# Four conditioning tiles moved into the first block's down stage, and the first block mixed behind 20 instead of 26 gate-up units

## The diff under test

Vector 3's four tiles (12 to 15) load and are multiplied between 0.2 and 0.95 of the first block's down stage. In the second block's gate-up stage only vector 4's four tiles and the folding of the Fourier input weights stay, between 0.1 and 0.7 of the first run of units. That run has 20 units instead of 26, so 24 instead of 18 are left for the side work behind the mixing projections, and the normalization's rows are placed between 0.5 and 0.85 of it instead of 0.72 and 0.9.

```diff
+K1, NA, NB = 20, 0.5, 0.85
...
-                bg1 += spread(norm_steps(prev, pslot, l, 1, n2, "mix")[1:], 0.72 if late else 0.2, 0.9 if late else 0.8)
+                bg1 += spread(norm_steps(prev, pslot, l, 1, n2, "mix")[1:], NA if late else 0.2, NB if late else 0.8)
...
                 if late:
-                    bg1 += spread(mod_steps(0, 3, 5) + [lambda: fold_in(0)], 0.05, 0.7)
-                k1 = 26 if late else min(18, len(units) - 10)
+                    bg1 += spread(mod_steps(0, 4, 5) + [lambda: fold_in(0)], 0.1, 0.7)
+                k1 = K1 if late else min(18, len(units) - 10)
...
             bgd = []
+            if l == 0 and i == 0:
+                bgd += spread(mod_steps(0, 3, 4), 0.2, 0.95)
```

## What the kernel has to compute

```
mod = adaln(c, w_mod[l], b_mod[l])       # silu(c) @ w_mod + b -> (B, 1, 9, D)
mod_c = adaln(c_ctx, w_mod[l], b_mod[l])
h = ffn_sublayer(h, mod, 0, norm_g[l, 0], ffn_w_gu[l, 0], ffn_w_down[l, 0])
hc = ffn_sublayer(hc, mod_c, 0, norm_g[l, 0], ffn_w_gu[l, 0], ffn_w_down[l, 0])
# mix_in: n = rmsnorm(h, g) * (1 + mod[..., 4, :]) + mod[..., 3, :];  z = n @ w_in
# ffn_sublayer: h + 0.5 * gate * ((silu(gt) * up) @ w_down),  gt, up = split(n @ w_gu)
h = mix_out(h, mod, y_lru, ga, u, v, f, gmlp_ws[l], gmlp_bs[l], w_out[l])
h = ffn_sublayer(h, mod, 6, norm_g[l, 2], ffn_w_gu[l, 1], ffn_w_down[l, 1])
```

## Baseline

| what | us |
|---|---|
| measured, median of 3 | 4910.33 (4906.3 to 4914.26) |
| the profiled execution's own time | 4903.81 |
| its span, slowest core | 4902.3 |
| TensorE busy | 4670.2 (95%) |
| VectorE busy | 1979.3 (40%) |
| ScalarE busy | 1876.2 (38%) |
| GpSimd busy | 1008.1 (21%) |

### Profiler output for the unedited kernel

How to read it: one execution, slowest core, us unless ns; L and a number is a source line. 1 busy time by engine, 2 the same in 40 slices (tenths; PEclk the granted TensorE clock), 3 DMA queues, 4 the chain that set the end, 5 groups by cost and what they waited for, 6 DMA issues and landing times.

```text
span 4902.3 us, 83457 instructions; the slowest of 8 cores (4872.5 to 4902.3 us)
## 1 busy us (share of the span) xinstructions
PE 4670.2 (95%) x28826; PEld 2731.4 (56%) x28993; DVE 1979.3 (40%) x3009; ACT 1876.2 (38%) x2860; POOL 1008.1 (21%) x955
## 2 busy tenths in 40 slices
PE   6988899999979999999999999999998899999998
PEld 3554556555446666665546655566655345556554
DVE  2325343534464433423222353434346443443422
ACT  2224433434475332322122263534347643342421
POOL 1413121303112111211121130312111132131220
PEclk9999999999999999999999999999999999999999
DMA  9987777888666867878575565656566654444534
GB/s 187 170 189 180 194 188 196 207 197 205 197 183 196 226 171 200 202 180 209 164 219 143 167 182 170 190 166 177 164 194 200 199 183 147 163 136 159 168 109 154
DMA packets 328821, 886.62 MB, mean 181 GB/s; under 512 B 36190, under 2 KB 99550, under 8 KB 327006
## 3 DMA queue, kind: packets, MB, share of 16 engines
q1 hardware_dynamic: 283630, 734.71, 47.5%
q0 software_dynamic: 44784, 146.56, 19.2%
HBM read 885.80 MB, written 200.07 MB: 222 GB/s over the span
## 4 chain that ended last, share of the span: by engine, by line
PE 82%; DMA 5%; DVE 4%; ACT 4%; issue 3%; POOL 0%; SPq 0%; DVEq 0%; ACTq 0%; POOLq 0%
PE ps L1733 23%; PE ps L1738 23%; PE ps L1751 22%; PE ps L1762 6%; PE ps L1786 4%; PE ps L1772 2%; DVE arena L2191 1%; DMA arena<-wgu_h 1%; DMA xc_d<-arena 1%; DVE arena L2185 1%; ACT L2010 1%; DMA wgu_s<-arena 1%; DVE arena L2073 1%; DMA hf_d<-arena 1%; ACT arena L2010 1%
## 5 line engine op out<-in xcount | busy, mean ns | idle before, releaser
L1733 PE MATMUL ps<-arena 128*128 128x384 bf16 (+2 forms) x7460 | 1424.8, 333 | 53.9 <-ACT arena L1920 29.9
L1738 PE MATMUL ps<-arena 128*128 128x384 bf16 (+2 forms) x7518 | 1428.3, 333 | 12.3 <-DVE arena L2064 11.0
L1751 PE MATMUL ps<-arena 128*128 128x384 bf16 (+2 forms) x7528 | 1306.8, 333 | 16.4 <-DVE arena L2073 8.8
L2064 DVE TENSOR_TENSOR arena<-arena,ps 128x384 bf16<-128x384 bf16 (+2 forms) x946 | 533.9, 569 | 1764.9 <-PE ps L1738 1314.0
L1733 PEld LDWEIGHTS ps<-arena 128*128 128x128 bf16 x7528 | 731.7, 98 | 585.3 <-issue 70.4
L1751 PEld LDWEIGHTS ps<-arena 128*128 128x128 bf16 x7568 | 740.6, 98 | 555.7 <-issue 25.7
L1738 PEld LDWEIGHTS ps<-arena 128*128 128x128 bf16 x7528 | 738.0, 98 | 553.1 <-issue 28.0
L1920 ACT ACTIVATE arena<-ps 128x384 bf16<-128x384 f32 (+2 forms) x946 | 467.6, 500 | 1372.5 <-PE ps L1733 1323.5
L2299 POOL TENSOR_TENSOR arena<-arena 128x768 f32<-128x768 f32 (+3 forms) x270 | 477.4, 1768 | 1616.9 <-ACT arena L1932 1595.2
L1932 ACT ACTIVATE arena<-arena 128x768 f32<-128x768 f32 (+4 forms) x344 | 268.5, 782 | 847.0 <-DVE arena L2073 476.8
L2073 DVE SCALAR_TENSOR_TENSOR arena<-ps,arena 128x384 f32<-128x384 f32 (+2 forms) x344 | 216.9, 631 | 585.9 <-PE ps L1751 585.5
(11 more groups left out here) (121 smaller groups left out, 2681.3 us busy)
## 6 DMA issues: line engine op xcount, KB each, us to landing
arena<-wgu_s SPq DMA_DIRECT2D x495, 512.0 KB, 5.1
arena<-wdn_s SPq DMA_DIRECT2D x352, 352.0 KB, 4.2
arena<-wmod_h POOLq DMA_DIRECT2D x72, 512.0 KB, 9.1
hT<-arena SPq DMA_DIRECT2D x48, 768.0 KB, 7.8
arena<-hT SPq DMA_DIRECT2D x96, 384.0 KB, 6.3
arena<-win_s SPq DMA_DIRECT2D x66, 512.0 KB, 5.0
wgu_s<-wgu_h POOLq DMA_DIRECT2D x66, 512.0 KB, 8.1
arena<-xc_d SPq DMA_DIRECT2D x64, 384.0 KB, 6.9
```

The lines of the kernel that those rows point to most:

```text
L1733: mm = e.matmul(M.PS[s["b0"]][:, 0:n], ap[:, kc * 256:kc * 256 + 128], x[:, kc, off:off + n], start=(kc == 0), stop=(kc == KC - 1))
L1738: mm = e.matmul(M.PS[s["b1"]][:, 0:n], ap[:, kc * 256 + 128:kc * 256 + 256], x[:, kc, off:off + n], start=(kc == 0), stop=(kc == KC - 1))
L1751: mm = e.matmul(ps[:, 0:n], ap[:, jj * 128:jj * 128 + 128], M.hid[:, j, off:off + n], start=(j == 0), stop=(j == JC - 1))
L2064: e.tensor_tensor(M.hid[:, s["j"], off:off + n], M.sg[s["q"]][:, 0:n], M.PS[s["b1"]][:, 0:n], ALU.mult).then_inc(S["hid"], 1)
```

## Forecast, written ahead of the run

TensorE sets the end almost everywhere, so only its shorter waits in about 230 us of the early part count: 3 (loads) + 1 (norm's rows) + 6 (side work) = 10 us, 4910.3 to 4900 us, range 4889 to 4914.

## Measured

About level: a run takes 0.32% less time than it did.

The changed kernel takes 0.9968 of the time of the kernel before (95% interval 0.9958 to 0.9979): 15.7 us less of 4910.3, so 4894.6 us. The profiled execution took 4894.32 us, its slowest core 4892.8 us, against 4903.81 and 4902.3.

What follows compares the result with a forecast made beforehand.

Steps and rivals of the forecast that it cites:

- the step on the loads: Second block's gate-up stage: moving four tiles, about 21 us against some 10 us of room, saves 3 us of 11.
- The feared stall: First block's down stage: the four casts overrun it, 21 us against 10 us of room, and TensorE waits 11 us.
- The norm's rows: Before the mixing: the first block's normalization gets more time between rows; the 1.94 us wait for its last row goes, 1 us.
- The side work behind the projections: After the mix: 24 units instead of 18 hide the same side work; 6 us of 11.7 us of bank waits go.
- The strongest way to slower: Down stage stalls TensorE 11 us, the 8.46 us wait stays, 6 us won later: near 4921 us; slower 0.13.
- a long wait costs a slower clock behind it: Second block's gate-up stage: after the 8.46 us wait, matmuls take 2.72 and 2.77 us instead of 1.46, adding 2.6 us.

## Looking back

### Why the prediction was wrong in the size of the gain, and in one step

The time forecast was 4900 us, 10 us less than before; measured were 15.7 us less, at 0.9968 of before. The direction held, the size was a third too small, and the step on the loads was wrong in its reasoning.

**The main cause of the gain, and the failed step.** The main cause is that TensorE no longer waits, 6.5 to 9.0 us on every core, for a weight tile whose ring buffer was still being written back. With the move alone, the first down stage and the 26 gate-up units together took 134.7 us (63.1 + 71.6) instead of 146.3: 11.6 us less, the largest part of the measured gain, and TensorE waited for no DMA in the 26 units on any core. The forecast set 21 us of loading for the four tiles against 10 us of room of the DMA engines in the first down stage, concluded that the move could not fit, and counted 3 us. This step failed in two ways.

First, the cost was too high. It divided the 1.05 MB that a tile is in float32 by the 202 GB/s of the profile, but the profile counts such a tile with the 512 KB that land in bf16:

```profile
arena<-wmod_h POOLq DMA_DIRECT2D x72, 512.0 KB, 9.1
```

By their share times its length, the DMA engines were busy for 45.2 us of the down stage before, 58.9 with the move alone and 57.8 with the change (means over the cores): by this estimate 12.6 to 13.7 us for the four tiles, not 21. The room of the whole stage was 12.3 us of its 57.5, where the 10 us came from 40 us of it. So the tiles nearly fitted. The feared stall was 2.2 us of waits, beside 1.6 us of moved matmuls (four times 0.41), in a stage that grew by 4.7 us.

Secondly, it read an 8.46 us wait beside a DMA share of 1.04 as a lack of room. The chain shows that the load itself took 6.09 us and was held up by the 22.45 us write-back of the tile that had been in the buffer (16.3 to 22.5 us over the cores, with 6.1 to 12.1 for the load behind it). With the write-backs of two gate-up tiles put off by a block, and no load moved, the 26 units took 79.2 instead of 88.8 us while the DMA share was still 0.99. Two things made the four tiles costly there. They slowed the write-back: with seven eighths of their bytes taken away it landed in 4.5 to 6.7 us and the long wait was gone on all cores, though the tiles kept their places in the ring. And each holds one of seven buffers and gives TensorE only 0.41 us of work, so four among the gate-up tiles shorten the time in which a write-back has to land: with them moved out, the buffer is needed again 29.7 instead of 22.7 us into the stage. This second part is worked out from the timelines; no run shows it by itself.

The write-back goes out on SyncE's queue while the casts come in on GpSimd's. The Trainium skill ("DMA: Bandwidth & Descriptors", section "Queues, rings and completion order") says that each DMA engine takes turns between the queues it has work for, packet by packet. The runs agree as far as they go: with the four tiles' casts cut to an eighth, the write-back landed in 4.5 to 6.7 us instead of 16.3 to 22.5.

**Part of it was given back.** With 20 units before the mixing instead of 26, the remaining conditioning tiles and the fold of the Fourier weights fall into a shorter stretch. The 20 units took 63.2 us, where the 26 of the move alone, less six units of 2.6 us, make 56.0: 7.2 us lost, on the slowest core as 2.09 us for a conditioning tile, 3.42 us for ScalarE's copies of the fold, and a stretch at a lower clock. The 3.42 us come from the norm's rows, placed earlier in the same stretch: with them back in its last quarter this wait was 0.68 us. That did not win the time back, as the waits for ScalarE's reading of the gate bank grew from 1.0 to 2.9 us and the 20 units still took 62.8: it is ScalarE that the shorter stretch crowds. Over both stages the change keeps 5.3 of the 11.6 us (62.2 + 78.8 against 146.3). That the forecast had 3 us there is luck: a near number from a wrong argument.

**The norm's rows.** Forecast: 1 us, for a wait of 1.94 us. The projections got 2.3 us shorter (38.8 to 36.5). With the rows put back to the last quarter of the 20 units the projections took 42.5 us: in a shorter run the earlier start of the rows is worth 6.0 us there, and 3.9 us over all, since 1.5 us come back later and 0.4 in the 20 units.

**The side work behind the projections.** Forecast: 6 us, from 24 units instead of 18 under the same convolution, gating and squares. Measured: 6.9 us (69.8 against 62.9 for the same 18 units). That thinner side work frees TensorE was right: with the side work pressed into the first three quarters of the 24 units they took 83.7 instead of 78.5 us. But the relief was not shared as forecast, 6 of 11.7 us from both banks: the waits for VectorE's reading of the up bank went from 4.0 us to none, those for ScalarE's reading of the gate bank stayed (7.3 and 7.7 us). All of TensorE's idle time in this stretch fell from 15.3 to 9.9 us (means over the cores), and the rest of the 6.9 us is matmul time.

**The two parts together.** Over the five stages from the first down stage to the second, the moved tiles alone gave 11.1 us, the 20 units alone 3.4, the whole change 15.2. With the eight tiles left in place, the shorter run made the 20 units 75.0 us long, with a write-back of 23.96 us ahead of TensorE on one core, and the projections 42.1 us. The tiles' move is what most of the gain rests on; the new split together with the earlier rows of the norm adds 4.1 us to it. The split without these rows adds nothing that can be seen: with the tiles moved, 20 units and the rows late the five stages took 317.3 us, against 317.5 with the tiles moved alone.

**The strongest way to slower**, a down stage that stalls for 11 us while the long wait stays, did not come: the down stage grew by 4.7 us and the wait was gone. Its time was also off by its own terms: 11 us and 2.6 us of lower clock more, 6 us less, make 4918 and not 4921.

**Clock.** That a long wait costs a slower clock behind it was counted at 2.6 us, and holds: in the changed kernel eight matmuls behind the 3.42 us wait took 2.76 us instead of 1.46, about the lower of the two levels, 1.2 against 2.4 GHz, and the next eight 1.68, while the 2.09 us wait was followed by matmuls at full speed. The Trainium skill ("TensorE: Matmul & The Clock Gate", "Part 1: The HAM clock gate") says that the clock is held low until activity releases it; the trace agrees.

### What to carry to other kernels

When an engine waits for a load in a ring of buffers, follow the chain one link further back: ask when the load was issued and what its buffer waited for, before comparing bytes with bandwidth. A tile that gives the busy engine little work takes a ring turn as well as its bytes, so put such tiles where no buffer has a slow write-back, or write back where the queue is calm. When bytes are divided by the profile's GB/s, count them as the profile does. When side work is paced by units, count units on both sides of a split: a longer stretch thins it, a shorter one crowds what remains.

### What was not expected of the hardware

- The landing time of one and the same 512 KB write-back depends on what loads beside it: 16.3 to 22.5 us over the cores of the kernel before, 4.5 to 6.7 us with less cast traffic.
- A conditioning tile that is cast while it loads kept the DMA engines busy for 3.2 to 3.4 us (12.6 to 13.7 us for four), an estimate from share times length of the down stage.
- A DMA share of 0.99 did not mean that TensorE was starved: with two write-backs put off it was 0.99 for 32 us, and TensorE was busy for 31.53 of them.
- The stage means over 8 cores of one profiled execution told kernels apart (sums of 313.4, 317.5 and 325.2 us) where timed ratios of 0.9968, 0.9983 and 0.9983 with intervals of up to 0.58% did not order them. Each sum is of one execution, though, and how far it varies from one execution to the next was not measured: the second down stage, which no edit was aimed at, took 72.8 to 75.7 us in these runs, so differences of 3 us and less between sums are not shown.
